# Down groups: one bank emptied by ScalarE, three residual additions on GpSimd, weight sums first in both groups

## The diff under test

In the down groups, ScalarE copies bank X to tE after product 3, and product 6 waits for that copy instead of for VectorE's addition. VectorE adds banks Z and X to tD and tS in place, as in other groups, instead of to `x1v`. GpSimd then makes three additions into `x1v` for a group: `r3` from tE in the group itself, `r0` and `r1` from the complete tD and tS during the next group. Of the weight sums of a unit, three stand before the subtraction `d` of the first group (one at place 0, two at place 1) and two before that of the second; what else is in the line follows at place 2 of the second group.

```diff
--- before.py
+++ after.py
@@ -228,7 +228,11 @@
                     line += [("a", pair, i) for i in ((0, 1, 3, 4) if p[2] % 2 else (2,))]
             if u[0] == "gate" and s == 5 and u[1] > 0:
                 line += [("m", u[1] - 1, i) for i in ((2,) if u[1] - 1 < 8 else (0, 1, 3, 4))]
-            steps.append(take(share(len(line), 7 - s + 7 * (ng - 1 - g))))
+            if u[0] == "dn":
+
+                steps.append(take((1, 1 if g == ng - 1 else 2)[s] if s < 2 else len(line) if g == ng - 1 else 0))
+            else:
+                steps.append(take(share(len(line), 7 - s + 7 * (ng - 1 - g))))
             k = share(len(slow), max(1, 7 * slow_left - s))
             tsteps.append(slow[:k])
             slow = slow[k:]
@@ -526,7 +530,7 @@
                     pe.wait_ge(VD.h, VD.at("d", n, g))
                 elif s == 5:
                     pe.wait_ge(VD.h, VD.at("s", n, g))
-                elif kind in ("cv", "vb", "gate", "ff"):
+                elif kind in ("cv", "vb", "gate", "ff", "dn"):
                     pe.wait_ge(AD.h, AD.at("x3", n, g))
                 else:
                     pe.wait_ge(VD.h, VD.at("x3", n, g))
@@ -995,7 +999,7 @@
             kind = u[0]
             X, Y, Z = banks_of(n, g)
             v.wait_ge(MM.h, MM.at("p", n, g, 6))
-            if kind in ("wo", "dn"):
+            if kind == "wo":
                 v.wait_ge(GD.h, GD.at("r1", n, g))
                 add_residual(v, 1, block_of(n, g) + 8, bank(X), ("x6", n, g))
                 return
@@ -1073,10 +1077,9 @@
                 v.wait_ge(VD.h, VD.at("cv", 2 * u[1], 2))
                 v.tensor_tensor(out=bu[:, 2 * u[1], 512:1024], in0=bank(X), in1=R3[0][:, 512:1024],
                                 op=ALU.mult).then_inc(VD.h, VD.up("x3", n, g))
-            elif kind in ("wo", "dn"):
+            elif kind == "wo":
                 v.wait_ge(MM.h, MM.at("p", n, g, 3))
-                if kind == "wo":
-                    v.wait_ge(residual_load(1, j).h, residual_load(1, j).at("x"))
+                v.wait_ge(residual_load(1, j).h, residual_load(1, j).at("x"))
                 add_residual(v, 1, j, bank(X), ("x3", n, g))
             elif merge is not None:
                 gated_a(v, merge, 1)
@@ -1350,6 +1353,7 @@
                 if n >= 47:
                     group(v, n, g, tail=n > 47)
             group_tail(v, N_DL - 1, 0)
+            v.wait_ge(GD.h, GD.at("r1", max(n for n, u in enumerate(UNITS) if u[0] == "dn"), 1))
             for b in range(NB):
                 last_residual(v, 0, b)
             for b in range(NB):
@@ -1517,6 +1521,9 @@
                 a.activation(out=tE[p], in_=bank(X), func=AF.Silu).then_inc(AD.h, AD.up("x3", n, g))
                 a.wait_ge(VD.h, VD.at("z5", n, g))
                 a.activation(out=tD[p], in_=tD[p], func=AF.Silu).then_inc(AD.h, AD.up("siluD", n))
+            elif kind == "dn":
+                a.wait_ge(MM.h, MM.at("p", n, g, 3))
+                a.copy(out=tE[p], in_=bank(X)).then_inc(AD.h, AD.up("x3", n, g))
             elif kind == "wo":
                 residual_square(a, 1, u[1], ("x3", n, g))
                 residual_square(a, 0, u[1] + 8, ("y4", n, g))
@@ -1687,18 +1694,39 @@
                 g.tensor_tensor(out=SF[:, h, :], in0=SF[:, h, :], in1=tE[TE["sqf", h, b]], op=ALU.add).then_inc(
                     GD.h, GD.up("sqf", h, b))
 
-        def group_adds(g, n, i):
+        def wo_adds(g, n):
+
+            j, p = block_of(n, 0), PAR[n, 0]
+            g.wait_ge(residual_load(0, j).h, residual_load(0, j).at("x"))
+            g.wait_ge(residual_load(1, j + 8).h, residual_load(1, j + 8).at("x"))
+            g.wait_ge(VD.h, VD.at("d", n, 0))
+            x = x1v[:, 0, j, :]
+            g.tensor_tensor(out=x, in0=tD[p], in1=x, op=ALU.add).then_inc(GD.h, GD.up("r0", n, 0))
+            g.wait_ge(VD.h, VD.at("s2", n, 0))
+            x = x1v[:, 1, j + 8, :]
+            g.tensor_tensor(out=x, in0=tS[p], in1=x, op=ALU.add).then_inc(GD.h, GD.up("r1", n, 0))
+
+        def down_finish(g, n, i):
 
             j, p = block_of(n, i), PAR[n, i]
-            if UNITS[n][0] == "wo":
-                g.wait_ge(residual_load(0, j).h, residual_load(0, j).at("x"))
-                g.wait_ge(residual_load(1, j + 8).h, residual_load(1, j + 8).at("x"))
-            g.wait_ge(VD.h, VD.at("d", n, i))
+            g.wait_ge(VD.h, VD.at("z5", n, i))
             x = x1v[:, 0, j, :]
             g.tensor_tensor(out=x, in0=tD[p], in1=x, op=ALU.add).then_inc(GD.h, GD.up("r0", n, i))
-            g.wait_ge(VD.h, VD.at("s2", n, i))
+            g.wait_ge(VD.h, VD.at("x6", n, i))
             x = x1v[:, 1, j + 8, :]
             g.tensor_tensor(out=x, in0=tS[p], in1=x, op=ALU.add).then_inc(GD.h, GD.up("r1", n, i))
+
+        def down_adds(g, n):
+
+
+            for i in groups_of(n):
+                g.wait_ge(VD.h, VD.at("d", n, i))
+                was = BEFORE[n, i]
+                if UNITS[was[0]][0] == "dn":
+                    down_finish(g, *was)
+                g.wait_ge(AD.h, AD.at("x3", n, i))
+                x = x1v[:, 1, block_of(n, i), :]
+                g.tensor_tensor(out=x, in0=tE[PAR[n, i]], in1=x, op=ALU.add).then_inc(GD.h, GD.up("r3", n, i))
 
         def final_gpsimd(g, h, b):
             if b in FINAL_GPSIMD[h]:
@@ -1735,7 +1763,7 @@
                 load_weights(g, n + 3)
             for n in range(32, 40):
                 j = n - 32
-                group_adds(g, n, 0)
+                wo_adds(g, n)
                 if j:
                     add_square(g, 1, j)
                     add_square(g, 0, j + 8)
@@ -1749,9 +1777,10 @@
             second_norm_factor(g, 0)
             for n in range(42, N_DL):
                 if UNITS[n][0] == "dn" and UNITS[n][1] > 0:
-                    for i in groups_of(n):
-                        group_adds(g, n, i)
+                    down_adds(g, n)
                 load_weights(g, n + 3)
+                if UNITS[n][0] == "dn" and UNITS[n][1] > 0 and UNITS[n + 1][0] == "ff":
+                    down_finish(g, n, dn_groups(UNITS[n][1]) - 1)
             off, sz = JOFF[UNITS[N_DL + 3]]
             g.wait_ge(MM.h, MM.at("p", N_DL - 1, 0, 4))
             g.dma_start(out=ba(PCS[0], sz), in_=wpack[:, off:off + sz]).then_inc(LD.h, LD.up(N_DL + 3))
```

## The program it belongs to

```python
D_MODEL, BATCH, SEQ, D_FF = 2048, 4, 2048, 5632
def swiglu(h, w_gate, w_up, w_down):
    return (jax.nn.silu(h @ w_gate) * (h @ w_up)) @ w_down
def reference(...):
    proj = rmsnorm(x, norm1_g) @ w_in                  # (B, S, 8192)
    ...                                                # conv mixer, pooling mixer, gated merge
    x = x + merged @ w_o
    h2 = rmsnorm(x, norm2_g)
    x = x + swiglu(h2, w_gate, w_up, w_down)
    return rmsnorm(x, final_g)
```

## Where the time went without the edit

| | before |
|---|---|
| median of 3 runs | 1493.7 us |
| lowest, highest of the runs | 1493.35, 1756.75 us |
| the profiled execution's own time | 1492.66 us |
| span of its slowest core (core 3) | 1491.1 us |
| spans of the 8 cores | 1486.4 to 1491.1 us |
| TensorE (PE) busy | 1433.1 us, 96% |
| VectorE (DVE) busy | 1074.8 us, 72% |
| ScalarE (ACT) busy | 288.3 us, 19% |
| GpSimd (POOL) busy | 275.8 us, 18% |
| share of the chain that ended last | PE 87%, DVE 5%, issue 4%, ACT 2% |
| granted TensorE clock, core 3 | 0.989 of full speed |

### Its profile

How to read it: one execution, slowest core, us unless ns; L and a number is a source line. 1 busy time by engine, 2 the same in 40 slices (tenths; PEclk the granted TensorE clock), 3 DMA queues, 4 the chain that set the end, 5 groups by cost and what they waited for, 6 DMA issues and landing times.

```text
span 1491.1 us, 22073 instructions; the slowest of 8 cores (1486.4 to 1491.1 us)
## 1 busy us (share of the span) xinstructions
PE 1433.1 (96%) x6862; PEld 643.8 (43%) x6862; DVE 1074.8 (72%) x1674; ACT 288.3 (19%) x474; POOL 275.8 (18%) x287
## 2 busy tenths in 40 slices
PE   8999999999999999999999999999999999999994
PEld 3444444344444444444444344434443444344441
DVE  4877788766677768476767976697669866976454
ACT  3611101222111223330011011101110111011143
POOL 0200000000000046520000420042003200320065
PEclk9999999999999999999999999999999999999997
DMA  9944356556655596534444444444544455445525
GB/s 233 169 67 75 57 78 98 78 75 85 92 83 77 79 254 127 93 57 85 85 85 85 86 85 85 85 85 81 90 85 79 80 90 91 74 80 90 89 59 205
DMA packets 26175, 143.18 MB, mean 96 GB/s; under 512 B 3024, under 2 KB 3280, under 8 KB 11472
## 3 DMA queue, kind: packets, MB, share of 16 engines
q0 software_dynamic: 17568, 116.40, 48.2%
q1 hardware_dynamic: 8496, 25.37, 5.1%
HBM read 249.77 MB, written 8.39 MB: 173 GB/s over the span
## 4 chain that ended last, share of the span: by engine, by line
PE 87%; DVE 5%; issue 4%; ACT 2%; DMA 1%; POOL 0%; DVEq 0%; POOLq 0%; SPq 0%; ACTq 0%
PE ps L475 85%; PE ps L497 1%; DMA arena<-x_t 1%; DVE arena L979 1%; DVE arena L923 1%; DVE arena L867 1%; DVE arena L1061 1%; DVE arena L1131 1%; ACT arena L1392 0%; ACT arena L1576 0%; DVE arena L818 0%; POOL arena L1708 0%; DVE arena L886 0%; DVE arena L1067 0%; ACT arena L1556 0%
## 5 line engine op out<-in xcount | busy, mean ns | idle before, releaser
L475 PE MATMUL ps<-arena 128*128 128x512 bf16 x6384 | 1393.0, 380 | 28.9 <-DVE arena L1061 11.2
L475 PEld LDWEIGHTS ps<-arena 128*128 128x128 bf16 x6384 | 620.0, 98 | 799.5 <-issue 69.7
L867 DVE TENSOR_TENSOR arena<-arena 128x1024 bf16<-128x1024 bf16 x450 | 318.6, 734 | 6.6 <-DMA arena<-wpack 3.9
L1649 POOL DMA_DIRECT2D arena<-wpack x105 | 56.9, 542 | 809.1 <-PE ps L475 789.2
L979 DVE TENSOR_TENSOR arena<-ps,arena 128x512 f32<-128x512 f32 x192 | 128.0, 684 | 45.3 <-PE ps L475 28.6
L1086 DVE TENSOR_TENSOR arena<-arena,ps 128x512 f32<-128x512 f32 x106 | 72.6, 685 | 83.8 <-PE ps L475 83.6
L1460 ACT COPY arena<-ps 128x512 f32<-128x512 f32 x106 | 61.7, 582 | 360.3 <-PE ps L475 354.6
L1061 DVE TENSOR_TENSOR arena<-ps,arena 128x512 f32<-128x512 f32 x106 | 72.7, 686 | 41.7 <-PE ps L475 36.2
L1067 DVE TENSOR_TENSOR arena<-ps,arena 128x512 f32<-128x512 f32 x106 | 72.9, 687 | 19.1 <-PE ps L475 17.2
L1009 DVE TENSOR_TENSOR arena<-ps,arena 128x512 f32<-128x512 f32 x63 | 43.5, 690 | 48.4 <-PE ps L475 48.4
L1698 POOL TENSOR_TENSOR arena<-arena 128x512 f32<-128x512 f32 x40 | 56.6, 1415 | 86.9 <-DVE arena L1061 68.7
(11 more groups left out here) (101 smaller groups left out, 590.3 us busy)
## 6 DMA issues: line engine op xcount, KB each, us to landing
arena<-wpack POOLq DMA_DIRECT2D x106, 1024.0 KB, 9.7
arena<-x_t SPq DMA_DIRECT2D x8, 1024.0 KB, 15.2
arena<-x_t SPq DMA_DIRECT2D x16, 512.0 KB, 14.5
out<-arena SPq DMA_DIRECT2D x32, 256.0 KB, 2.8
arena<-wpack POOLq DMA_DIRECT2D x16, 320.0 KB, 5.2
arena<-x_t SPq DMA_DIRECT2D x1, 128.0 KB, 2.6
prm<-sparams SPq DMA_DIRECT2D x1, 64.0 KB, 2.6
pos_sb<-pos SPq DMA_DIRECT2D x1, 8.0 KB, 11.8
```

Source lines behind the costliest of these rows:

```text
L475: ins = pe.matmul(out, lhs(k), rhs(k), start=(k == first), stop=(k == last), skip_group_check=True)
L867: v.tensor_tensor(out=weight(n, name), in0=q[a], in1=q[c], op=op).then_inc(VD.h, VD.up("w", n, i))
L1649: g.dma_start(out=ba(RAW[wslot(n)], sz), in_=wpack[:, off:off + sz]).then_inc(LW[wslot(n)].h, LW[wslot(n)].up(n))
```

## Measured

The edit saved 1.0% of the run time.

| | before | after |
|---|---|---|
| median of the runs | 1493.74 us | 1478.69 us |
| ratio to before, 95% interval | | 0.9899 [0.9885, 0.9913] |
| the profiled execution's own time | 1492.66 us | 1478.63 us |
| span of its slowest core | 1491.1 us (core 3) | 1477.1 us (core 0) |

The account below looks back on a forecast made before the run. TensorE sets the pace, held up in down groups by VectorE's queue; 16 units losing about 1.26 us make 20 us, and 16 times about 1.1 us, 18 us, comes back: 1476 us, range 1470 to 1485.

Parts of the forecast that it names:

- Where the time was: Down groups: TensorE waits for VectorE; a unit of 56 matmuls takes 13.23 us where 11.97 us are needed.
- An operation taken off VectorE: Down groups: one operation per group goes to ScalarE as a 0.58 us copy; VectorE then has 9 and 8 operations.
- What is left: Down units: one residual and three sums ahead of the subtraction end near 3.3 us; 0.1 to 0.2 us a unit remains.
- The loss that could be had back: Down units: about 1.26 us lost in each of 16 units, 20 us, the most expected back.
- three reasons: Down groups: one operation per group off VectorE, sums split three and two, GpSimd waits before the last two residuals dropped.
- The way to the other side: Down groups: GpSimd's third add stretches the next group's sums; TensorE waits 0.3 us more a unit, 1499 us.

## Review

### Why the prediction came out right, and where its reasons did not

The forecast was 1476 us, 18 us faster; measured were 1478.69 us, 15.05 us faster.

**Where the time was: right.** It was said that the down units make TensorE wait for VectorE, 13.23 us a unit against some 12 us of products. After the change a steady unit (the second to fourth of a stage) takes 12.28 us, swiglu units take 12.09 us as before, and the 32 down groups, two a unit, give 14.8 of the 15.05 us.

**The main cause.** TensorE waits less for VectorE in the first group of each down unit: a steady one went from 7.19 to 6.24 us, against the 6.04 us of a group that waits for nothing. Before, all five weight sums stood in that group, and product 6 waited 0.65 us for VectorE's addition of bank X, which stood behind four of them. Two parts of the change shorten the group. With the sums split three and two, ahead of the subtraction `d`, the first group has fewer operations in it and its sums no longer run while GpSimd adds; that alone brought the kernel from 1493.1 to 1484.39 us. With GpSimd's two old additions made a group later, VectorE no longer waits 0.32 us for them just ahead of the sums and `d`; that alone brought it to 1485.26 us (against 1493.58 us). The two together, with bank X left to VectorE, took 1477.86 us, which can't be told from the whole change at 1478.69 us. The late additions alone shorten a steady first group by 0.41 us with the sums in the old order (7.19 to 6.78 us) and by 0.42 us in the new (6.65 to 6.23 us), near the 0.32 us of the wait that they drop; that the wait is all of it is not shown, since their place moved too.

**An operation taken off VectorE: the reason that failed.** The prediction counted VectorE's operations (12 in the first group before, 9 after) and named the hand-over of bank X to ScalarE first among what brings them down. With the hand-over undone, and so 10 operations in the first group, the steady first group took 6.23 us against 6.24 us: the total isn't what binds any more, but how early `d` comes. VectorE's addition of bank X then stands straight behind `d` and `s`, with no sum between, and nothing waits for it. The hand-over was worth something where a weight sum still stood between `s` and that addition: with the old order of the sums and GpSimd's adds made late, it took the 32 down groups from 208.47 to 204.15 us. The prediction also calls the operation that TensorE waited for in the chain before a subtraction; the row at 1153.12 is this addition of bank X, so the hand-over did aim at the wait that was there. But with the new order of the sums alone that wait is gone too, and TensorE waits only for `d`, 0.44 us in a steady unit.

**What is left: mis-sized.** The prediction left 0.1 to 0.2 us a unit, 1.6 to 3.2 us in all. The steady units do keep 0.20 us. But it took all 16 units for alike, and the first group of each of the four stages still takes 7.37 us, 1.33 us above 6.04 us. There the group before is a swiglu group, which leaves three VectorE operations ahead of the sums instead of one. Left over are 12 times 0.20 and 4 times 1.33 us, 7.7 us. With no sum ahead of `d` (the run with the sums behind `d` and `s`) this group took 6.04 us, so the sums are what delays it. The loss that could be had back was larger than estimated too: 215.75 us less 32 times 6.04 us is 22.5 us, against the 20 us of the forecast. The forecast took 11.97 us for a unit that waits for nothing, where swiglu units take 12.09 us, and so a loss of 1.26 us for every unit; a steady unit lost 1.14 us, the first unit of a stage 1.9 to 2.2 us. So the gain was 0.95 us in each of 12 steady units and about 3.3 us in the four first ones together, not 1.1 us in each of 16.

**Why the size came out near.** It was worked out as the loss less a remainder, whatever removes the loss, and so did not need all three reasons. Loss and remainder were both taken too small, by 2.5 and by some 5 us, and the two errors offset each other in part: that is luck.

**The way to the other side: a real mechanism, kept out by the order.** It was that GpSimd's third add would run into the next group's sums and stretch them. In the changed kernel no weight sum of a down unit takes over 0.77 us on any core. Where the order lets them meet, they pay: in the run with only the hand-over added, whose third add ran at the start of the next unit, two sums took 2.31 us and nothing was gained (1493.28 us in one run), and with the sums placed behind `d` and `s`, amid the adds, three sums took 4.67 us and the kernel 1518.64 us, 1.7% slower than before.

### What to carry to other kernels

Ask of each operation on a loaded engine not how long it is but whether it stands ahead of the one that the bottleneck waits for next: an operation behind it can be free to keep, while a short wait ahead of it is paid for. Additions made late, which had kept VectorE waiting for 0.32 us, gave 0.41 us a unit here. When work is moved to GpSimd, put its additions where VectorE does not combine two operands from SBUF; with the same operations the kernel took 1478.69 or 1518.64 us here, by the order of the sums alone. And take the units at the seam of two stages apart from the steady ones before multiplying a saving by their number.

### What the runs showed of the hardware

A VectorE operation with both operands in SBUF (the weight sum) and a GpSimd add delay each other, mostly as if they took turns. In the kernel before, on core 3, a sum started at 1150.84; the add that started at 1151.08, while it ran, took 1.57 us instead of 1.27 us and ended at 1152.65; and the sum that started at 1152.04, before that end, took 1.16 us instead of 0.68 us. It ended at 1153.20, 0.55 us after the add, close to the 0.6 us that a sum needs alone. VectorE operations with one operand in PSUM kept their 0.67 to 0.69 us beside the adds in every run. The Trainium skill says this in "SBUF — State Buffer", section "Who interferes with whom": a VectorE instruction with two SBUF inputs contends with a GpSimd instruction that reads SBUF; one with at most one SBUF input, outside the two-port modes, does not. The traces here agree.

The Trainium skill says in "SBUF — State Buffer", section "SBUF: two separate sides", that whichever of the two starts first gets the shared ports for its whole instruction. By the starts on record this was not always so here. Changed kernel, core 3, first swiglu group behind a down stage:

```profile
1013.99 3.42 DVE L871 TENSOR_TENSOR arena<-arena 128x1024 bf16<-128x1024 bf16 x1
...
1014.36 1.28 POOL L1714 TENSOR_TENSOR arena<-arena 128x512 f32<-128x512 f32 x1
1015.59 1.26 POOL L1717 TENSOR_TENSOR arena<-arena 128x512 f32<-128x512 f32 x1
```

The sum is on record 0.37 us before the first add, yet both adds ran at their usual length, one behind the other, and the sum ended at 1017.41, 0.56 us after the second. A sum can so lose to two adds in a row; no run here shows why, nor whether its recorded start is when it first asked for the ports. In this place it cost nothing, since swiglu units took 12.09 us all the same.
